# Moving the transposes of cached keys into the first attention jobs, and one more counted tile from ScalarE to VectorE

## The diff under test

Four things. ScalarE counts one tile of the search (the sample's) instead of two, VectorE six. The eviction of the spatial gate's product in chunk u goes from four ScalarE instructions to one VectorE instruction, ahead of each round. The cached blocks are all handled after chunk q, keys first: two high halves at the end of q, the rest within the first fourteen attention jobs, and TensorE turns key block j in job j; the loads use three buffers in rotation throughout. The attention order is tiles 0, 1, 2, sample, 3 and on (was 0, 1, sample, 2 and on), and the three late masks stand in jobs 2, 6 and 10 (were 1, 3, 5).

```diff
-ON_ACT = 2
+ON_ACT = 1
-ATT_TILES = [0, 1, LAST] + list(range(2, LAST))
+ATT_TILES = [0, 1, 2, LAST] + list(range(3, LAST))
-        tie = [d[:, 0:TOK] for d in dump]
+        tie = [[d[:, 0:TOK] for d in dump], [view(RW, oX + 4608 * i + 1024, [TOK], F16) for i in range(2)]]
         def kc_slot(u):
-            return u % 2 if u < 8 else (u - 8) % 3
+            return u % 3
-        MASK_JOBS = {2 * i + 1: EARLY_MASKS + i for i in range(NS - EARLY_MASKS)}
+        MASK_JOBS = {4 * i + 2: EARLY_MASKS + i for i in range(NS - EARLY_MASKS)}
-                src = a["cache_v" if u < 8 else "cache_k"][0, 0].rearrange("s h d -> s (h d)")
+                src = a["cache_k" if u < 8 else "cache_v"][0, 0].rearrange("s h d -> s (h d)")
...
# GpSimd: the step of chunk q loses its cached block; after the chunks:
+            def cached_low(u):
+                pool.wait_ge(kc_hi, u + 1)
+                v = kchl[u % 2] if u < 8 else Vs[:, u - 8]
+                pool.tensor_tensor(v[:, :, 1, :], heads(kc32[kc_slot(u)]), v[:, :, 0, :],
+                                   ALU.subtract).then_inc(kc_lo, 1)
+            cached_low(0)
+            cached_low(1)
             pool.wait_ge(post_evac, n_unit(NC - 1, LAST) + 2)
...
+            for u in range(2, 16):
+                cached_low(u)
...
# TensorE: eight turns ahead of the first qk become
             for j in range(NJ):
                 if j + 3 < NJ:
                     qk(j + 3)
+                if j < 8:
+                    turn_cached(j)
...
# ScalarE
+            def cached_high(u):
+                act.wait_ge(kc_loaded[kc_slot(u)], 16 * kc_loads(u))
+                if 2 <= u < 8:
+                    act.wait_ge(kc_turned, u - 1)
+                out = kchl[u % 2] if u < 8 else Vs[:, u - 8]
+                act.activation(out[:, :, 0, :], heads(kc32[kc_slot(u)]), ACT.Copy).then_inc(kc_hi, 1)
...
                     E(c, t, rep)
-                    if searching(c, t):
-                        sign_count(c, t, 0)
...
-                    if NAMES[c] == "u":
-                        sgu_evac(c, t, rep)
+                    if searching(c, t):
+                        sign_count(c, t, 0)
...
                     lagged(R, c, t, rep, 2)
-                    if searching(c, t):
-                        sign_count(c, t, 1)
...
             for j in range(NJ):
                 if j + 2 < NJ:
                     exp(j + 2)
+                if j < 8:
+                    cached_turned(j)
+                if j + 2 < 16:
+                    cached_high(j + 2)
...
# VectorE
+            def sgu_evac(t):
+                p = par(cC["u"], t)
+                dve.wait_ge(spatial_done, t + 1)
+                wait_r_free(dve, cC["u"], t, p)
+                dve.scalar_tensor_tensor(out=heads(r32[p], GROUPS), in0=heads(bank(6 + t % 2), GROUPS), scalar=1 / WS,
+                                         in1=bs.unsqueeze(2).broadcast_to([P, GROUPS, P]), op0=ALU.mult,
+                                         op1=ALU.add).then_inc(spatial_evac, 1)
...
             for b in range(1, 32):
+                if b < NT:
+                    sgu_evac(b)
                 bit_round(b)
```

More of the change, by code:

```diff
@@ L221, in encoder_step @@
         cnt, need = tiny(8), tiny(8)
-        signs, fix = tiny(2), tiny(2)
+        signs, fix = tiny(ON_ACT), tiny(ON_ACT)
         bits = tiny(33).bitcast(U32)
@@ L801, in step @@
                     lagged(not_vs(B), c, t, rep, 1)
[L802 to L806, removed]
                 steps(pool, c, step, *LOOP[0 if c == 0 else 1])
@@ L1073, in _, with turn_cached @@
             pe.wait_ge(evac_done, NC * NT)
-            for i in range(8):
-                pe.wait_ge(kc_lo, 8 + i + 1)
+            def turn_cached(i):
+                pe.wait_ge(kc_lo, i + 1)
                 if i >= 2:
@@ L1320, in dup_q @@
                 act.activation(v[:, :, 1, :], v[:, :, 0, :], ACT.Copy).then_inc(dup_done, 1)
[L1322 to L1329, removed]
             def vs_squares(c, t, rep):
@@ L1466, in _ @@
                 steps(act, c, step, *((4, 8) if c == NC - 1 else LOOP[c]))
+                if c == NC - 1:
+                    cached_high(0)
+                    cached_high(1)
                 if c in FLUSHED:
@@ L1503, in cached_turned @@
                 act.activation(kTs[:, :, i * P:(i + 1) * P], bank16(1 + 2 * (i % 2)), ACT.Copy).then_inc(kc_evac, 1)
[L1505 to L1513, removed]
             exp(0)
@@ L1803, in _ @@
             link(dve.memset(cand, 0))
+            dve.wait_ge(ln_loaded, 48)
+            sgu_evac(0)
             for j in range(NS):
@@ L1851, in mask @@
                 sc = scores[:, SC_OFF[t]:SC_OFF[t] + S]
-                eq, rank = tie[0][:, 0:S], tie[1][:, 0:S]
+                eq, rank = (x[:, 0:S] for x in tie[j >= EARLY_MASKS])
                 link(dve.tensor_scalar(rank, sc, kth[:, j:j + 1], None, ALU.is_gt, ALU.add,
@@ L1873, in peak @@
                     dve.wait_ge(cmask_ready, 1)
-                if t >= 2:
+                if t == LAST:
                     dve.wait_ge(mask_ready, 1)
```

## What the kernel has to compute

```python
q, k, v, qi, ki, wi, u, vs = jnp.split(xn @ w_in, offsets, axis=-1)     # q, k, qi, ki rotary
score = einsum('bths,bth->bts', relu(einsum('bthd,bsd->bths', qi, ki)), wi) * idx_scale
top_val, top_idx = lax.top_k(where(allowed, score, -inf), 256)           # per query
attn = softmax(q . k[top_idx] * 64**-0.5) @ v[top_idx]                   # sample: cache rows come first
vn = layernorm(gelu(vs)); s = einsum('gij,bcjge->bcige', masked(w_s), vn) + b_s
sgu = gelu(u) * s
h = x + concat(attn, sgu) @ w_out
y = h + (silu(hn @ w_gate) * (hn @ w_up)) @ w_down
```

## Where the time went without the edit

| what | us |
|---|---|
| median of three runs (lowest, highest) | 1463.13 (1462.37, 1468.41) |
| the profiled execution, and its span | 1470.07, 1468.1 |
| PE / DVE / ACT / POOL busy over the span | 1288.5 / 827.8 / 717.2 / 444.4 |
| ScalarE's sign counts, first to last start | 240.1 to 431.7 |
| 300 to 400: PE / DVE / ACT busy | 95.4 / 90.7 / 79.8 |
| 480 to 520: PE / DVE / ACT / POOL busy, granted clock 0.50 | 14.6 / 15.4 / 19.3 / 11.0 |

### One profiled run, no edit

How to read it: one execution, slowest core, us unless ns; L and a number is a source line. 1 busy time by engine, 2 the same in 40 slices (tenths; PEclk the granted TensorE clock), 3 DMA queues, 4 the chain that set the end, 5 groups by cost and what they waited for, 6 DMA issues and landing times.

```text
span 1468.1 us, 29504 instructions
## 1 busy us (share of the span) xinstructions
PE 1288.5 (88%) x10636; PEld 927.3 (63%) x10636; DVE 827.8 (56%) x1512; ACT 717.2 (49%) x1408; POOL 444.4 (30%) x518
## 2 busy tenths in 40 slices
PE   5968887999995347788997999999999998999997
PEld 3443334544443225566454888888888887888887
DVE  4323675789988275997755655555555552212022
ACT  3545788888785524886333544444444442001011
POOL 4772436377279300000202333333333310000001
PEclk9987999999998578999998999999999999999999
DMA  5221000112111200101430222222222128121013
GB/s 192 87 63 32 15 13 34 58 45 79 58 31 31 77 1 16 58 17 59 138 115 29 59 57 57 57 57 57 57 57 57 29 79 212 44 79 37 0 30 90
DMA packets 81596, 86.69 MB, mean 59 GB/s; under 512 B 6768, under 2 KB 63120, under 8 KB 81520
## 3 DMA queue, kind: packets, MB, share of 16 engines
q1 hardware_dynamic: 76112, 75.07, 17.7%
q10 hardware_dynamic: 4848, 8.99, 1.6%
q0 software_dynamic: 560, 1.61, 0.4%
HBM read 72.34 MB, written 13.31 MB: 58 GB/s over the span
## 4 chain that ended last, share of the span: by engine, by line
PE 52%; DVE 8%; ACT 3%; issue 2%; POOL 2%; DMA 2%; SPq 1%; POOLq 0%; DVEq 0%; ACTq 0%
PE PS L1155 28%; PE PS L1212 14%; PE PS L1118 5%; DVE M L1891 2%; DVE M L1880 2%; PE PS L1015 1%; PE PS L1038 1%; PE PS L1068 1%; DMA M<-in_w_down 1%; SPq L647 1%; ACT M L1481 1%; PE PS L1199 1%; ACT M L1492 1%; PE PS L1132 0%; DVE M L1857 0%
## 5 line engine op out<-in xcount | busy, mean ns | idle before, releaser
L1155 PE MATMUL PS<-M 128*128 128x264 f16 x3696 | 420.7, 278 | 9.6 <-ACT M L1600 9.6
L1155 PEld LDWEIGHTS PS<-M 128*128 128x128 f16 x3696 | 363.3, 98 | 66.5 <-ACT M L1600 10.2
L889 PE MATMUL PS<-M 128*128 128x512 f16 (+1 forms) x1512 | 306.9, 364 | 3.6 <-DVE M L441 3.6
L1212 PE MATMUL PS<-M 128*128 128x256 f16 x2112 | 233.5, 274 | 5.9 <-DVE M L2113 5.9
L889 PEld LDWEIGHTS PS<-M 128*128 128x128 f16 (+1 forms) x1512 | 139.5, 103 | 154.2 <-issue 14.2
L1212 PEld LDWEIGHTS PS<-M 128*128 (+1 forms) x2112 | 207.3, 98 | 31.7 <-issue 6.8
L683 POOL TENSOR_TENSOR small<-small 128x1 f32<-128x1 f32 x27 | 5.5, 205 | 520.9 <-ACT M L1547 271.1
L1787 DVE TENSOR_SCALAR_CACHE_REDUCE M<-M,small 128x384 f16<-128x384 f32 (+5 forms) x162 | 132.9, 880 | 0.8
L837 POOL TENSOR_TENSOR M<-M 128x264 f32<-128x264 f32 x44 | 34.8, 791 | 283.1 <-ACT M L1600 283.1
L1952 DVE SCALAR_TENSOR_TENSOR M<-M 128x2048 f16<-128x2048 f32 (+1 forms) x44 | 89.0, 2025 | 36.2 <-ACT M L1538 36.2
L2113 DVE SCALAR_TENSOR_TENSOR M<-PS,M 128x256 f32 (+1 forms) x32 | 13.6, 424 | 165.7 <-PE PS L1212 165.6
(11 more groups left out here) (177 smaller groups left out, 1903.5 us busy)
## 6 DMA issues: line engine op xcount, KB each, us to landing
M<-in_w_in SPq DMA_DIRECT2D x24, 512.0 KB, 3.8
M<-in_w_gate SPq DMA_DIRECT2D x22, 512.0 KB, 4.1
M<-in_w_up SPq DMA_DIRECT2D x22, 512.0 KB, 5.2
M<-in_w_down SPq DMA_DIRECT2D x20, 512.0 KB, 3.9
M<-in_x_prompt SPq DMA_DIRECT2D x16, 512.0 KB, 4.8
M<-in_w_out SPq DMA_DIRECT2D x8, 512.0 KB, 3.8
h_scratch<-M ACTq DMA_DIRECT2D x8, 512.0 KB, 5.0
M<-h_scratch SPq DMA_DIRECT2D x16, 256.0 KB, 7.7
```

What stands on the lines that cost most here:

```text
L889: last = pe.matmul(bank(b)[:, 0:w], xnT[:, ds(t, 1), k, s, :].squeeze(1), wt[wbuf(c)][:, k * w:(k + 1) * w], start=(k == 0 and i == 0), st ...
L1155: last = pe.matmul(o, wsp[x][:, zw, wb, k * P:(k + 1) * P], ablk[:, ab, za, k * HT + s * SC:k * HT + (s + 1) * SC], start=(name not in kep ...
L1212: last = pe.matmul(o[:, 0:256], cols[:, ds(m * SC + r * P, P)], wt[dc % 2][:, f, :], start=(f == 0 and i == 0), stop=(f == FT - 1 and i == 2))
```

## On the chip

Change in run time: +2.0%.

The kernel after takes 1499.46 us (median of four, 1492.69 to 1500.54), the kernel before 1465.77 us beside it; the ratio is 1.0202, 95% interval [1.0177, 1.0228], some 30 us slower (the two medians lie 34 us apart, the two spans 30.6 us). The spans of the two profiled executions are 1468.1 and 1498.7 us.

What follows compares the result with a forecast made beforehand. Search and projection were taken to go in step, 31 rounds of 6.2 us, with VectorE waiting for ScalarE's counts. The terms +15 - 6 - 18 + 5 gave -4 us, so 1459 us, range 1446 to 1475.

Steps and rivals of the forecast that it cites:

- the sum: Whole kernel: +15 for rounds, -6 for chunk q, -18 before attention, +5 in the first jobs, together -4 us, 1459 us.
- the longer rounds: Search, 31 rounds of 6.2 us: 15 us of VectorE's added work lengthens them, mostly in u and v.
- VectorE's 43 us of added work: Search: 37 us for one more count and some 6 us for nine gate evictions; 28 us expected to go into waits.
- 35 us of waits: Search and projection, 240 to 433 us: VectorE waits 35 us in all for ScalarE's counts, giving it some room.
- The count's price: Search: one more count of 1024 columns on VectorE, 1.28 us and about 1.2 us after overlap, makes 37 us.
- nine evictions by their work: Search: the nine gate evictions moved to VectorE add some 6 us of work.
- ScalarE's count carries the search over to the projection: Search to projection: ScalarE's count passes the longer rounds on, so q starts 15 us later.
- chunk q would be 6 us shorter: Chunk q: GpSimd loses eight halves of 1.76 us, TensorE is close behind, so q is perhaps 6 us shorter.
- The removed stretch before attention: After q: VectorE's 30.6 us of idle before the first job, including turning of cached keys, goes; about 18 us less.
- The cost in the first jobs: First fourteen attention jobs: cached work returns beside 27 us of masks, and part of it shows, 5 us more.
- the four early masks: Before the first jobs: they take about 38 us of VectorE and end just in time.
- The slower case that was named: Whole kernel: hardly any added work fits the waits, loads delay first jobs; +30 - 4 - 18 + 15, 1486 us; chance 0.25.

## Afterwards

### Why the prediction was wrong

The prediction was 1459 us, 4 us less than before, within 1446 to 1475; the kernel took 30 us more. The main cause of the loss is VectorE's sixth count: with that count alone put back on ScalarE, 1.53% or 22 us came back, and cutting it from 1024 to 288 columns took a kernel that had the gate's eviction back on ScalarE from 1483.5 to 1456.1 us. The second cause is the gate's eviction standing ahead of the first count in VectorE's queue: with it alone put back on ScalarE 14.5 us came back, and with both put back the kernel was 10 us faster than before.

Term by term the sum missed 34 us: 17 for the late start of the search, 8 for the longer rounds, 7 for the first jobs and 2 for chunk q. The larger cause, the count, stood in the sum, and too small; the late start was missing from it.

- **That 28 of VectorE's 43 us of added work would go into 35 us of waits was the step that failed.** Those waits were one of 12.6 us ahead of the first judgement and 22.6 us in all the others, so 28 us did not fit into the rounds. Between the first and the 31st judgement VectorE had 44 us more work; 21 us went into its idle time, which left no wait, and the thirty rounds took 210.4 instead of 187.2 us, 23 us more where the sum had 15 (k 6.19 to 7.55 us a round, v 5.68 to 6.67).
- **The count's price was right, but it is not all of the price.** The count takes 1.2 us a round. Judging and turning the bits, two instructions on 7 columns, took 27 us over the 31 rounds before and 32 us after, and the sum had no term for that. That longer rounds do it is not shown: it was still 31 us with the count put back, and 36 with the eviction put back. It goes by what GpSimd happens to run beside them.
- **The late start was not in the sum at all, and is its largest single miss.** I priced nine evictions by their work, 6 us. In an in-order queue the first eviction brings its own wait: the first count started at 243.6 instead of 221.6 us. From the scores to the first judgement it is 42.2 us after, 24.6 before and 24.8 with the eviction on ScalarE, so the eviction costs 17 us there. The thirty rounds behind it take 210.4 us with the eviction on VectorE and 211.4 us with it on ScalarE: behind the first judgement no loss through it is seen. Moving the eviction behind the counts of its round gave 13 us of it back at the first judgement and lost most of that in longer rounds, and the time did not move clearly.
- **That ScalarE's count carries the search over to the projection was right.** The 31st judgement came 40.3 us later and the projection's end 36.1 us; the sum had 15 and 9.
- **That chunk q would be 6 us shorter without its cached blocks** was roughly right, but only with the search as before: from the first transposes of q to the last, 64.9 us before, 60.4 with both parts put back, 67.8 after, where q's first steps still hang on the long rounds.
- **The removed stretch before attention** was 18 us in the sum and 18.0 us in the trace (19.8 to 1.8 us).
- **The cost in the first jobs** was 5 us in the sum and 12.2 us in the trace. The direction was right and the term too small: I counted on the masks to cover the work, but they cover three jobs, and ScalarE's eviction of 1.02 us and cast of 0.63 us stand in its queue in the others. The order of tiles is at most 3 us of it, since with the old order the jobs still took 201.9 us. That it is the cached work is read from the timeline and was not tested by itself; the places of the late masks changed with it.
- **That the four early masks end just in time** erred to the safe side: VectorE had been idle for 11.7 us when the first job came.
- **The slower case that was named** came by its direction and not by its steps. It had 30 us of longer rounds, because hardly any added work would fit, and 15 us in the first jobs, 23 us more in all, 1486 us. The rounds gave 23 and the jobs 12 us; that the time went beyond its 1486 us is the late start, which it lacked too. Its chance of 0.25 was too small. The row on which it could be judged was VectorE's busy share, 90.7 of 100 us from 300 to 400 us: an addition of a fifth to each round does not fit there.

### What to carry to other kernels

An idle total is not room: split it by when it falls and by what ends it, and leave out waits ahead of the first item of a chain. When an engine is 90% busy in a loop that other engines follow, added work is free only until its waits in the loop are used up (here 21 of 44 us); what is beyond that lengthens every round, for all engines. Before putting an instruction ahead of others in an in-order queue, price its own wait (its inputs and its buffer), not its length.

### What the runs showed of the hardware

VectorE's two instructions on 7 columns, which judge a round and turn its bits, take 0.23 us, or anything up to 1.3 us. The long ones are those that meet a GpSimd instruction on 256 or 512 columns: in the kernel after, all 26 that took over 0.4 us end within 0.04 us of the end of one. GpSimd in one round of chunk k of the kernel after, beside VectorE's judgement (354.47, 1.01 us, to 355.48) and bits (355.51, 1.07 us, to 356.58):

```profile
354.19 1.26 POOL L736 TENSOR_TENSOR M<-M 128x512 f32<-128x512 f32 x1
355.41 1.16 POOL L763 TENSOR_TENSOR M<-M 128x512 f16<-128x512 f32 x1
```

The judgement ends when the addition ends (355.45), the bits when the subtraction ends (356.57). The counts, which write out a running sum, are 1.27 us with and without GpSimd work beside them. The Trainium skill, "SBUF — State Buffer", section "Who interferes with whom", says that a VectorE instruction with two inputs in SBUF, or one in a two-port mode, and a GpSimd instruction that reads SBUF exclude each other for the whole instruction, and that the form of tensor_scalar that also writes its accumulator is not among those that take the shared pair. This case's trace agrees with both, with the numbers above; in which mode the judgement ran it does not show. One meeting goes against the first: in the kernel before, judgement and bits keep their 0.23 us beside a GpSimd instruction of 1.02 us on 4 columns, and there the measurement decides.

```profile
228.76 1.02 POOL L772 TENSOR_TENSOR small<-small 128x4 f32<-128x4 f32 x1
```

```profile
228.81 0.23 DVE L1793 TENSOR_SCALAR small<-small 128x7 uint32<-128x7 f32 x1
229.07 0.23 DVE L1799 SCALAR_TENSOR_TENSOR small<-small 128x7 uint32<-128x7 uint32 x1
```

What follows for such a chain: a short VectorE instruction on the critical path can cost five times its length, and work that releases a GpSimd instruction just ahead of it pays for that: with the gate's eviction moved to just before the judgement, the turning of the bits took 26 instead of 17 us over the 31 rounds.
